# RWKV scan of a DiT kernel: the chunk inverse by block sweeps on four array tiles, with grams, loras and one product moved

## The chip, the cores and the metric

One core of one Trainium2 chip runs the whole program. The metric is the device time of one execution in microseconds (us); lower is better. A core has TensorE (PE, its weight loads are PEld), VectorE (DVE), ScalarE (ACT), GpSimd (POOL) and SyncE (SP), which here only issues DMAs.

## The reference, cut to what matters

The model has two layers. Layer 0 mixes with neighbourhood attention and a Hyena convolution, layer 1 with an RWKV-7 recurrence in both directions over 256 context tokens and 512 tokens; both have a gated feed-forward part. The change touches only the recurrence, which per head and direction is

```python
def update(s, w_t, k_t, v_t, kk_t, a_t):
    sa = jnp.einsum('ebhvk,ebhk->ebhv', s, kk_t)
    return s * w_t[..., None, :] - sa[..., :, None] * (kk_t * a_t)[..., None, :] + v_t[..., :, None] * k_t[..., None, :]
def step(s, inp):
    s = update(s, *inp[:5])
    return s, jnp.einsum('ebhvk,ebhk->ebhv', s, inp[5])
```

Here `kk` is the normalized key, `a` the gate rate (a sigmoid of a lora), `w` the decay (from another lora). After it come a group norm over each head, a bonus, a gate and the projection `w_o`.

## The kernel before

All data is fp32. The 1024 channels lie in 8 tiles of 128 (two heads each), the T = 768 tokens in 12 chunks of 64; `j` counts 6 pairs of chunks, `p` the chunk of a pair (it selects partitions 0 to 63 or 64 to 127), `h` the head, `e` the direction. Within a chunk the recurrence becomes products of 64x64 matrices. The strictly triangular gram A of decayed keys (`A_e`, masked to `AM`) gives I + A, and its inverse is needed. The 16x16 blocks on its diagonal go by DMA through DRAM into a layout of 96 partitions with one block and both directions each (SP, lines 2096 to 2137); GpSimd inverts them by 15 steps of one product and one difference (`sub`, lines 2179 and 2180), turns a copy (`turn`, 2188), and two DMAs write both to `inv_dram`. Eight DMAs load them as block-diagonal matrices `XY` (X the turned inverse, Y the inverse, both directions). GpSimd has zeroed `XY` before (2166). Then two levels double the block size: `w16, x16, y16` and `w32, y32`, five products per direction in line 2245, each followed on VectorE by a mask (`level`, 2688) or a difference (`lessen`, 2692).

```python
def squares(b, lhs, rhs):
    for j in range(6):
        for h in range(2):
            for p, pr in enumerate(H2):
                last = nc.tensor.matmul(PS[pr, b + h, 64 * j:64 * j + 64], lhs(pr, h, j), rhs(pr, h, j),
                                        start=True, stop=True)
```

Input rows and output rows are here the same half `pr`, so that two of the four 64x64 tiles of the array are in use; the grams (2259) read half `h` and write half `p`, and use four. The trace counts two records for each fp32 matmul and one for each transpose.

With the inverse come the solve (`oo_0, oo_1, oo_2`, line 2307), the chunks' transitions (`mr`, 2319 and 2332), their states (`n_e`), the gate lora and the bonus sums (`cg`), the outputs inside a chunk (`yt`), a chain of ten dependent steps over the chunks in both directions (`c`, 2385, with `st` on VectorE), the carried outputs (`ys`), the mean and variance of the norm (`mean`, `var`), its root spread back over the rows (`vr`) and the finish `f1, f2, z`.

The eight tiles run in a pipeline written out by hand: in each round, tile i is solved, tile n = i + 1 gets its features, grams and diagonal inverses, and tile c = i + 2 its normalized key and first lora. Every engine executes its own list in the order of the text; semaphores count the marks of each list (`PEM`, `DV`, `AC`, `PO`), and PSUM banks are handed on in the order of `FRONT` and `BACK`. Rounds begin while the r, k and v projections still run (line 1750; their weights are split on GpSimd, 2147 and 2149), and parts of the scan's lists are threaded between them. The front work of a tile is: tanh of the loras (2543), their halving on GpSimd (2161), a scan over the tokens (2698), two exponentials (2548, 2549), `rate` (2556), the products `kin` (2704), `ba` = kk times rate (2709) and `bt` (2713) on VectorE, then A and its mask (2730), the queries and keys (`rt` 2718, `kd` 2721, `kt` 2725), the transposes (2236), the other grams (2274, 2286) and the value grams `BV` (2298).

SP's order in a round is: lora weights of c, the 8 DMAs of the blocks of n (2106) once both directions are masked, their return (2109), the keys, queries and values of c, the gate weights, the two DMAs of the inverses (2131), the 8 loads of `XY` (2137).

## Time and profile before

| what | value |
| --- | --- |
| median of 3 runs | 2498.58 us (2491.85 to 2499.5) |
| profiled execution, its time | 2497.23 us |
| its span | 2495.4 us |
| share of the span: TensorE, VectorE, ScalarE, GpSimd | 92%, 38%, 26%, 35% |
| granted TensorE clock, mean | 0.96 of full speed |
| rounds of the scan | some 1530 to 2030 us of the span |

The profile page gives busy times by engine and by line; the trace views give the same for a stretch, with the wait that ended each idle time. Where two numbers lead a row of a timeline, they are start and length in us; a merged row has the number of instructions behind an x. A busy time of TensorE counts instructions in flight, several at a time, so that 92% isn't its capacity.

### The profile page before, as it was taken

How to read it: one execution, taken by the hardware profiler on the slowest of the kernel's cores; microseconds unless marked ns; L12 is line 12 of the kernel's file. 1: busy time of each engine (PE TensorE's matmuls, PEld its weight loads, DVE VectorE, ACT ScalarE, POOL GpSimd, SP SyncE). 2: the span in 40 equal slices, each digit the busy share in tenths (PEclk: the TensorE clock that was granted, in tenths of full speed). 3: DMA queues.
4: the chain of work that ended last, by engine and by line, in shares of the span. 5: the costliest groups of instructions: out<-in, count | busy, mean ns of one | idle time of the engine just before them, and what ended most of it. 6: DMA issues, size and time to landing. Idle time of an engine off the chain costs nothing. (4 is left out here: it accounts for less than half of the span.)

```text
span 2495.4 us, 50322 instructions
## 1 busy us (share of the span) xinstructions
PE 2289.3 (92%) x22240; PEld 1919.4 (77%) x22240; DVE 947.5 (38%) x1499; ACT 655.8 (26%) x1019; POOL 863.6 (35%) x699
## 2 busy tenths in 40 slices
PE   5999989979699999999969998999999987999997
PEld 3778855655399999999828987888888765888785
DVE  3112265980410000122397125676777524000123
ACT  4111066421410000122232133444444223011112
POOL 2222300100133434434215453333333243666562
PEclk9999999989799999999979999999999988999998
DMA  6555530001012121111212342222222121222221
GB/s 255 207 210 187 211 111 18 1 34 42 26 60 67 59 65 61 59 67 60 53 59 67 108 158 56 43 42 43 43 43 41 23 96 66 92 92 93 92 94 66
DMA packets 139265, 204.05 MB, mean 82 GB/s; under 512 B 87783, under 2 KB 97511, under 8 KB 131912
## 3 DMA queue, kind: packets, MB, share of 16 engines
q1 hardware_dynamic: 139080, 201.26, 25.0%
q8 instruction: 155, 2.54, 0.4%
q14 instruction: 30, 0.25, 0.0%
HBM read 183.93 MB, written 17.30 MB: 81 GB/s over the span
## 5 line engine op out<-in xcount | busy, mean ns | idle before, releaser
L258 POOL CAST TMP_r<-WR 128x1024 fp32r<-128x1024 f32 x120 | 126.8, 1056 | 728.2 <-DMA WR<-in_ffn_w_dram 438.4
L277 PE MATMUL PS<-H_r,TMP_r 128*128 128x384 f32 (+1 forms) x1088 | 330.2, 359 | 10.9 <-DVE Y_r L494 10.9
L277 PE MATMUL PS<-Y_r,TMP_r 128*128 128x384 f32 (+1 forms) x1088 | 330.0, 358 | 3.7 <-DVE H_r L494 3.7
L260 POOL TENSOR_TENSOR WR_r<-WR,TMP_r 128x1024 fp32r<-128x1024 f32 x120 | 289.5, 2412 | 9.6
L417 DVE TENSOR_TENSOR P<-TMP,PS 128x768 f32 (+1 forms) x44 | 36.1, 821 | 562.9 <-PE PS L277 562.9
L277 PEld LDWEIGHTS PS<-H_r,TMP_r 128*128 128x128 f32 x1088 | 202.2, 190 | 27.4 <-DVE Y_r L494 11.6
L277 PEld LDWEIGHTS PS<-Y_r,TMP_r 128*128 128x128 f32 x1088 | 201.5, 190 | 19.3 <-DVE H_r L494 4.0
L277 PE MATMUL PS<-H_r,WR_r 128*128 128x384 f32 x736 | 191.4, 341 | 0.0
L400 ACT ACTIVATE TMP<-PS 128x768 f32<-128x768 f32 (+1 forms) x44 | 31.0, 706 | 526.5 <-PE PS L277 526.5
L594 PE MATMUL PS<-H_r,TMP_r 128*128 128x384 f32 x704 | 150.8, 336 | 3.2 <-DVE H_r L632 2.2
L277 PE MATMUL PS<-Y_r,WR_r 128*128 128x512 f32 x352 | 139.4, 396 | 0.0
L277 PEld LDWEIGHTS PS<-H_r,WR_r 128*128 128x128 f32 x736 | 133.4, 189 | 0.0
L594 PEld LDWEIGHTS PS<-H_r,TMP_r 128*128 128x128 f32 x704 | 124.5, 188 | 3.8 <-DVE P L417 2.5
L1750 PE MATMUL PS<-P_r,TMP_r 128*128 128x384 f32 (+1 forms) x448 | 114.4, 348 | 5.9 <-POOL WR_r L2149 4.3
L594 PE MATMUL PS<-Y_r,TMP_r 128*128 128x512 f32 x352 | 109.7, 393 | 2.2 <-DVE Y_r L632 2.2
L270 POOL TENSOR_TENSOR WR_r<-WR,TMP_r 128x1024 fp32r<-128x1024 f32 x44 | 107.2, 2437 | 3.5
L1633 PE MATMUL PS<-H_r,TMP_r 128*128 128x384 f32 x352 | 94.7, 351 | 7.6 <-POOL WR_r L260 7.4
L268 POOL CAST TMP_r<-WR 128x1024 fp32r<-128x1024 f32 x44 | 46.7, 1061 | 153.7 <-DMA WR<-in_down_dram 153.7
L2147 POOL CAST TMP_r<-WR 128x1024 fp32r<-128x1024 f32 x24 | 42.6, 1776 | 144.2 <-DMA WR<-in_rw_w_rkv_dram 144.2
L1633 PE MATMUL PS<-H_r,WR_r 128*128 128x384 f32 x352 | 92.3, 344 | 0.0
L632 DVE TENSOR_TENSOR H_r<-P,H_r 128x768 fp32r<-128x768 f32 x44 | 44.2, 1042 | 124.2 <-ACT H_r L625 124.2
L1750 PE MATMUL PS<-P_r,WR_r 128*128 128x384 f32 (+1 forms) x320 | 91.3, 350 | 0.0
(320 smaller groups left out, 4538.3 us busy)
## 6 DMA issues: line engine op xcount, KB each, us to landing
WR<-in_ffn_w_dram SPq DMA_DIRECT2D x88, 512.0 KB, 3.5
TMP<-in_mod_w_dram SPq DMA_DIRECT2D x40, 1024.0 KB, 4.9
WR<-in_down_dram SPq DMA_DIRECT2D x44, 512.0 KB, 3.5
WR<-in_mix_w_in_dram SPq DMA_DIRECT2D x24, 512.0 KB, 7.0
WR<-in_rw_w_rkv_dram SPq DMA_DIRECT2D x24, 512.0 KB, 4.2
P<-in_mod_w_dram SPq DMA_DIRECT2D x4, 2048.0 KB, 21.7
vkr_dram<-extra SPq DMA_DIRECT2D x16, 384.0 KB, 4.8
scan_front<-vkr_dram SPq DMA_DIRECT2D x16, 384.0 KB, 4.0
```

Source lines behind the costliest of these rows:

```text
L258: nc.gpsimd.tensor_copy(hi, raw).then_inc(weights_hi, 1)
L260: nc.gpsimd.tensor_tensor(lo, raw, hi.bitcast(F32), ALU.subtract).then_inc(weights_split, 1)
L268: nc.gpsimd.tensor_copy(hi, raw).then_inc(weights_hi, 1)
L270: nc.gpsimd.tensor_tensor(lo, raw, hi.bitcast(F32), ALU.subtract).then_inc(weights_split, 1)
L277: last = nc.tensor.matmul(PS[:, bank + b, 0:h1 - h0], w, x[:, h0:h1], start=k + p == 0, stop=k == CT - 1 and p == 2)
L400: nc.scalar.activation(as_halves(GATE[:, u, 0:d.n], d.n), halves(bank, d.n), ACT.Silu)\
L417: nc.vector.tensor_tensor(as_halves(dst, d.n), as_halves(GATE[:, u, 0:d.n], d.n), halves(4 * u + 2, d.n), ALU.mult).then_inc(d.unit_free, 1)
L594: last = nc.tensor.matmul(PS[:, bank, 0:h1 - h0], w[:, at:at + 128], x[:, q % 4, h0:h1], start=k + p == 0, stop=k == FT - 1 and p == 2)
L632: nc.vector.tensor_tensor(d.lo[:, q % 4, :], P[:, q % FT, 0:d.n], d.hi[:, q % 4, :].bitcast(F32), ALU.subtract).then_inc(hid_split, 1)
L1633: last = nc.tensor.matmul(PS[:, 2 * u + b, 0:HALF], w, x[:, HALF * b:HALF * b + HALF], start=k + p == 0, stop=k == CT - 1 and p == 2)
L1750: last = nc.tensor.matmul(PS[:, kept_bank(t) + b, 0:h1 - h0], wt, x[:, k, h0:h1], start=k + p == 0, stop=k == CT - 1 and p == 2)
L2147: nc.gpsimd.tensor_copy(hi, raw).then_inc(weights_hi, 1)
```

## The change

- The inverse is no longer doubled up. The off-diagonal blocks of A are coupled with the diagonal inverses: `ta`, `tb` (directions 0 and 1) and `tx` (head 1 of both, in the other half), copied out of PSUM by ScalarE into `TL` and `TX`. Then three sweeps per direction, U = Y - T U, each a product on TensorE and one difference from PSUM on VectorE (`u1` to `u3`), give the full inverse in `UO`. GpSimd masks A to its off-diagonal blocks (`off_0, off_1`), behind `turn`.
- Sweeps, solve, value grams and turned keys use all four 64x64 tiles: head 1 reads one half and writes the other. `XY` gets a fifth part with the turned halves of head 1, by way of a new DRAM tensor `turned_dram`. It is zeroed once, not each round. The turned keys are matmuls against an identity instead of transposes.
- SP: 16 DMAs to `blk_dram` (8 after each direction's mask) instead of 8; 3 instead of 2 for the inverses; 8 loads for X, then 16 for Y and its turned copy, instead of 8 for all.
- `ba` moves from VectorE to GpSimd, before `sub`. The value grams `BV` of tile i move from the end of the previous round to between the sweeps. `l01, l11` and their tanh move from the head of a round to the end of the one before. `var`, `rec`, `vr`, `f1`, `f2`, `z` of tile i - 1 move behind the solve. A_0 stands between `u3_0` and `u3_1`, A_1 behind `oo_1`. `yt` stands behind `n_1`; the fillers of the chain slide by one place.

The core of the diff (SP, GpSimd, TensorE, then orders):

```diff
+    apart = np.stack([gram[:, 0, 0] & (s // 16 != q // 16), gram[:, 1, 0] & (s // 16 != q // 16)], 1)
+    t["blockmask"] = np.tile(apart, (2, 1, 1)).astype(f4)
...
+            (0, "ta tx tb u1_0 BV_0 u1_1 u2_0 BV_1 u2_1 u3_0"), (1, "A_0"), (0, "u3_1 oo_0 oo_1"), (1, "A_1"), (0, "oo_2"),
+            (-1, "var"), (0, "mr_0 mr_1"), (1, "kT_0"), (0, "mr_2 n_0"), (-1, "vr"), (0, "cg"), (1, "kT_1"), (0, "n_1 yt"),
+            (0, "c0_1 c1_1"), (1, "tV"), (0, "c0_2 c1_2"), (1, "tB_0"), (0, "c0_3 c1_3"), (1, "tB_1"), (0, "c0_4 c1_4"),
+            (1, "tK_0"), (0, "c0_5 c1_5"), (1, "KD_0"), (0, "c0_6 c1_6"), (1, "tK_1"), (0, "c0_7 c1_7"), (1, "CK_0"),
+            (0, "c0_8 c1_8"), (1, "KD_1"), (0, "c0_9 c1_9"), (2, "kk"), (0, "c0_10 c1_10"), (1, "CK_1"), (0, "ys"),
+            (2, "kr l00 l10"), (0, "mean"), (2, "l01 l11")))
...
+            (1, "scan_0 scan_1 kin_0"), (0, "u1_0 u1_1"), (1, "bt_0"), (0, "u2_0 u2_1"), (1, "kin_1"),
+            (0, "u3_0"), (1, "bt_1"), (0, "u3_1"), (1, "mA_0 mA_1"), (-1, "rec"),
+            (0, "m_0 r_0 m_1 r_1"), (-1, "f1 f2 z"), (1, "rt_0 kd_0"), (0, "m5_0 m5_1"), (1, "kt_0 rt_1"), (0, "n_0 bonus"),
...
+            (0, "ta"), (1, "ep_0"), (0, "tx"), (1, "en_0"), (0, "tb"), (1, "first_0 rate_0"), (0, "bv_0"),
+            (1, "ep_1 en_1 rate_1"), (0, "bv_1"), (1, "first_1 ends_0 ends_1"),
+            (0, "oo_0 oo_1 oo_2"), (-1, "groot"), (1, "kT_0"), (-1, "vwide"), (1, "acc_0"), (0, "gt"),
+            (1, "kT_1 tV tB_0 tB_1 tK_0 tK_1"), (2, "kc ksq"),
+            (2, "kroot kwide"), (0, "ys"), (2, "t00 t10"), (0, "sq"), (2, "t01 t11")))
+        PO = Marks(pool_done, ((1, "s00 s10 s01 s11 ba_0 ba_1 sub turn off_0 off_1"),))
...
+                    for e in range(2):
+                        sp.wait_ge(dve_done, DV[f"mA_{e}", n])
+                        blocks = AM[:, n % 2, e].rearrange("p h j t -> p (h j) t")
+                        for p in range(2):
+                            for b in range(4):
+                                at = 64 * p + BK * b
+                                sp.dma_start(blk_dram[e, :, p, b].rearrange("x s t -> s x t"),
+                                             blocks[at:at + BK, :, BK * b:BK * b + BK]).then_inc(blk_out, 16)
+                    sp.wait_ge(blk_out, 256 * n + 256)
...
+                        if mark == "sub":
+                            sp.dma_start(turned_dram.rearrange("e j p b s t -> (j p b) e (s t)"),
+                                         src[NBLK // 2:NBLK, :].rearrange("q (e n) -> q e n", e=2)).then_inc(inv16_out, 16)
+                    sp.wait_ge(inv16_out, 48 * n + 48)
+                    if here(i):
+                        sp.wait_ge(pe_done, PEM["tb", i])
+                    for p, b in PB:
+                        sp.dma_start(XY[64 * p + BK * b:64 * p + BK * b + BK, 0:2, :, :, BK * b:BK * b + BK]
+                                     .rearrange("s a h j t -> s (a h j) t"),
+                                     inv_dram[0:2, :, p, b].rearrange("a x s t -> s (a x) t")).then_inc(x0_in, 16)
+                    if here(i):
+                        sp.wait_ge(dve_done, DV["u3_1", i])
+                    for p, b in PB:
+                        sp.dma_start(XY[64 * p + BK * b:64 * p + BK * b + BK, 2:4, :, :, BK * b:BK * b + BK]
+                                     .rearrange("s a h j t -> s (a h j) t"),
+                                     inv_dram[2:4, :, p, b].rearrange("a x s t -> s (a x) t")).then_inc(y0_in, 16)
+                    for p, b in PB:
+                        at = 64 * (1 - p) + BK * b
+                        sp.dma_start(XY[at:at + BK, 4, :, :, BK * b:BK * b + BK].rearrange("s e j t -> s (e j) t"),
+                                     turned_dram[:, :, p, b].rearrange("e j s t -> s (e j) t")).then_inc(y0_in, 16)
...
+                pool.wait_ge(dve_done, DV["kmul", n])
+                for e in range(2):
+                    pool.wait_ge(act_done, AC[f"rate_{e}", n])
+                    PO.done(nc.gpsimd.tensor_tensor(AA[e], KK, AA[e], ALU.mult), f"ba_{e}", n)
                 if n:
-                    pool.wait_ge(pe_done, PEM["oo_2", n - 1])
-                    sub.link(nc.gpsimd.memset(XY[:, :, :, :, :].rearrange("p a h j t -> p (a h j t)"), 0.0))
-                    pool.wait_ge(inv16_out, 32 * n)
...
+                for e in range(2):
+                    PO.done(nc.gpsimd.tensor_tensor(AM[:, n % 2, e], AM[:, n % 2, e],
+                                                    LV[:, e:e + 1, :].unsqueeze(1).broadcast_to([128, 2, 6, TC]), ALU.mult),
+                            f"off_{e}", n)
...
+            def coupling(i):
...
+            def coupled(i, b, e, name):
+                for j in range(6):
+                    for h, p in HQ:
+                        last = nc.tensor.matmul(PS[H2[p ^ h], b + h, 64 * j:64 * j + 64], AM[H2[p], i % 2, e, h, j, :],
+                                                XY[H2[p], e, h, j, :], start=True, stop=True)
+                PEM.done(last, name, i)
+
+            def sweep(i, k, e):
+                name = f"u{k}_{e}"
+                b = back(name, i)
+                if k == 1:
+                    pe.wait_ge(y0_in, 256 * i + 256)
+                    pe.wait_ge(act_done, AC["tx", i])
+                    if e:
+                        pe.wait_ge(act_done, AC["tb", i])
+                else:
+                    pe.wait_ge(dve_done, DV[f"u{k - 1}_{e}", i])
+                u = {1: XY[:, 2 + e], 2: UO[:, e], 3: UE[:, e]}[k]
+                for j in range(6):
+                    for h, p in HQ:
+                        kr, orow = (H2[p], H2[p ^ h]) if k % 2 else (H2[p ^ h], H2[p])
+                        t = TL[kr, e, 0, j, :] if h == 0 else TX[kr, e, j, :] if k % 2 else TL[kr, e, 1, j, :]
+                        last = nc.tensor.matmul(PS[orow, b + h, 64 * j:64 * j + 64], t, u[kr, h, j, :],
+                                                start=True, stop=True)
+                PEM.done(last, name, i)
 
             def turned(n, e):
...
+                    coupling(i)
+                    sweep(i, 1, 0)
+                    value_gram(i, 0)
+                    sweep(i, 1, 1)
+                    sweep(i, 2, 0)
+                    value_gram(i, 1)
+                    sweep(i, 2, 1)
+                    sweep(i, 3, 0)
+                if here(n):
+                    pe.wait_ge(dve_done, DV["bt_0", n])
+                    pe.wait_ge(act_done, AC["first_0", n])
+                    gram(n, 0)
+                if here(i):
+                    sweep(i, 3, 1)
+                    pe.wait_ge(dve_done, DV["u3_0", i])
+                    pe.wait_ge(act_done, AC["bv_1", i])
+                    solve(i, "oo_0", [(0, j) for j in range(4)])
+                    pe.wait_ge(dve_done, DV["u3_1", i])
+                    solve(i, "oo_1", [(1, j) for j in range(4)])
+                if here(n):
+                    pe.wait_ge(dve_done, DV["bt_1", n])
+                    pe.wait_ge(act_done, AC["first_1", n])
+                    gram(n, 1)
                     if n == 0:
                         yield
...
+            def sweep(i, k, e):
+                name = f"u{k}_{e}"
                 v.wait_ge(pe_done, PEM[name, i])
+                if k == 1:
+                    v.wait_ge(y0_in, 256 * i + 256)
+                first = XY[:, 2 + e, 0, 0, 0:1]
...
```

## Rows read from the trace of the kernel before

**Rows 1.** The page: busy us, share of the span, instructions of each engine.

```profile
PE 2289.3 (92%) x22240; PEld 1919.4 (77%) x22240; DVE 947.5 (38%) x1499; ACT 655.8 (26%) x1019; POOL 863.6 (35%) x699
```

**Rows 2.** Timeline of VectorE, masks of the A gram: start, length, line, operands.

```profile
1500.02 0.96 DVE L2730 TENSOR_TENSOR scan_tokens<-PS,extra 128x768 f32<-128x768 f32 x1 [0.57 <-PE PS L2259]
...
1562.37 0.96 DVE L2730 TENSOR_TENSOR scan_tokens<-PS,extra 128x768 f32<-128x768 f32 x1 [0.18 <-PE PS L2259]
...
1686.59 0.96 DVE L2730 TENSOR_TENSOR scan_tokens<-PS,extra 128x768 f32<-128x768 f32 x1 [0.18 <-PE PS L2259]
...
1750.07 0.96 DVE L2730 TENSOR_TENSOR scan_tokens<-PS,extra 128x768 f32<-128x768 f32 x1 [0.18 <-PE PS L2259]
...
1870.71 0.96 DVE L2730 TENSOR_TENSOR scan_tokens<-PS,extra 128x768 f32<-128x768 f32 x1 [0.18 <-PE PS L2259]
...
1931.07 0.96 DVE L2730 TENSOR_TENSOR scan_tokens<-PS,extra 128x768 f32<-128x768 f32 x1 [0.18 <-PE PS L2259]
```

**Rows 3.** Timeline of the SP queue: issues of the blocks and their inverses.

```profile
1687.58 5.00 SPq L2106 DMA_DIRECT2D blk_dram<-scan_tokens  x8
1693.94 0.30 SPq L2109 DMA_DIRECT2D scan_small<-blk_dram  x1
...
1712.11 1.45 SPq L2131 DMA_DIRECT2D inv_dram<-scan_small  x2
1717.01 6.33 SPq L2137 DMA_DIRECT2D scan_back<-inv_dram  x8
...
1900.23 6.19 SPq L2137 DMA_DIRECT2D scan_back<-inv_dram  x8
1932.06 3.88 SPq L2106 DMA_DIRECT2D blk_dram<-scan_tokens  x8
...
1959.45 6.46 SPq L2137 DMA_DIRECT2D scan_back<-inv_dram  x8
```

**Rows 4.** Lines 2137, 2106: ns of one issue (min/median/max), first and last start.

```profile
L2137 SPq DMA_DIRECT2D scan_back<-inv_dram x64: 302/528/1975, 1532.7 to 1964.5; - x64
...
L2106 SPq DMA_DIRECT2D blk_dram<-scan_tokens x64: 303/470/1552, 1501.0 to 1935.5; - x64
```

**Rows 5.** Timeline of TensorE in three rounds; in brackets idle time and what ended it.

```profile
1726.50 4.47 PE L2245 MATMUL PS<-scan_back,scan_tokens 64*64 64x64 f32 x96 [2.24 <-DMA scan_back<-inv_dram]
...
1741.83 3.01 PE L2245 MATMUL PS<-scan_back 64*64 64x64 f32 x96
...
1747.18 1.95 PE L2307 MATMUL PS<-scan_back 64*64 64x128 f32 x32
1749.08 0.93 PE L2259 MATMUL PS<-scan_tokens,scan_front 64*64 64x64 f32 x48
1749.82 1.80 PE L2307 MATMUL PS<-scan_back 64*64 64x128 f32 x29
...
1908.96 3.02 PE L2245 MATMUL PS<-scan_back,scan_tokens 64*64 64x64 f32 x96 [0.35 <-DMA scan_back<-inv_dram]
...
1968.45 3.02 PE L2245 MATMUL PS<-scan_back,scan_tokens 64*64 64x64 f32 x96 [0.95 <-DMA scan_back<-inv_dram]
```

**Rows 6.** A stretch: length, busy PE, PEld, DVE, ACT, POOL; granted clock; DMA share; GB/s.

```profile
1728.50:1730.70 2.20, 2.20 (x48) 2.20 (x45) 0.90 (x1) 0.00 (x0) 0.90 (x2) 0.50 0.00 0
```

**Rows 7.** Timelines of GpSimd, VectorE, ScalarE (inversion), page group of line 260.

```profile
1697.16 1.07 POOL L2179 TENSOR_TENSOR scan_small<-scan_small 96x56 f32<-96x56 f32 x1
...
1710.70 0.28 POOL L2179 TENSOR_TENSOR scan_small<-scan_small 96x56 f32<-96x56 f32 x1
...
1697.14 0.95 DVE L2721 TENSOR_TENSOR scan_front<-scan_front 128x768 f32<-128x768 f32 x1
...
1710.86 1.28 ACT L2632 ACT_TABLE_LOAD   x1
...
L260 POOL TENSOR_TENSOR WR_r<-WR,TMP_r 128x1024 fp32r<-128x1024 f32 x120 | 289.5, 2412 | 9.6
```

**Rows 8.** Timeline of GpSimd in the last projections: the last weight split.

```profile
1494.84 2.93 POOL L2149 TENSOR_TENSOR WR_r<-WR,TMP_r 128x1024 fp32r<-128x1024 f32 x1
```

More of the change, by code:

```diff
@@ L2013, in hybrid_dit_kernel @@
                       "CK_0": (DV, "mL_0"), "KD_1": (DV, "mD_1"), "CK_1": (DV, "mL_1"), "kk": (AC, "kroot"),
-                      "kr": (DV, "kmul"), "vr": (DV, "f1"), "BV_0": (AC, "bv_0"), "BV_1": (AC, "bv_1")}
-        BACK = "w16_0 w16_1 x16_0 y16_0 x16_1 y16_1 w32_0 w32_1 y32_0 y32_1 oo_0 oo_1 oo_2 mr_0 mr_1 mr_2 n_0 yt n_1".split()
-        BACK_FREE = {"oo_0": (AC, "oo_0"), "oo_1": (AC, "oo_1"), "oo_2": (AC, "oo_2"), "mr_0": (DV, "r_0"),
+                      "kr": (DV, "kmul"), "var": (AC, "groot"), "vr": (DV, "f1"), "BV_0": (AC, "bv_0"), "BV_1": (AC, "bv_1")}
+        BACK = "ta tx tb u1_0 u1_1 u2_0 u2_1 u3_0 u3_1 oo_0 oo_1 oo_2 mr_0 mr_1 mr_2 n_0 n_1 yt".split()
+        BACK_FREE = {"ta": (AC, "ta"), "tx": (AC, "tx"), "tb": (AC, "tb"), "oo_0": (AC, "oo_0"), "oo_1": (AC, "oo_1"), "oo_2": (AC, "oo_2"), "mr_0": (DV, "r_0"),
                      "mr_1": (DV, "r_1"), "mr_2": (DV, "m5_1")}
@@ L2055, in projections_sp @@
                     next(scan)
+        PB = [(p, b) for p in range(2) for b in range(TC // BK)]
         def scan_sp(sp):
@@ L2252, in gram @@
+            def turned(n, e):
+                name = f"kT_{e}"
+                b = front(name, n)
+                for j in range(6):
+                    for h, q in HQ:
+                        t = slice(128 * j + 64 * q, 128 * j + 64 * q + 64)
+                        last = nc.tensor.matmul(PS[H2[q ^ h], b + h, 64 * j:64 * j + 64], KIN[e][H2[h], t], IDENT2[H2[h], :],
+                                                start=True, stop=True)
+                PEM.done(last, name, n)
             def gram(n, e):
@@ L2442, in scan_pe @@
                     solve(i, "oo_2", [(e, j) for e in range(2) for j in (4, 5)])
+                if here(i - 1):
+                    b = front("var", i - 1)
+                    pe.wait_ge(act_done, AC["sq", i - 1])
+                    PEM.done(turned_sums(b, FIN, 4), "var", i - 1)
+                if here(i):
                     transition(i, 0)
@@ L2449, in scan_pe @@
                     states(i, 0)
+                if here(i - 1):
+                    b = front("vr", i - 1)
+                    pe.wait_ge(act_done, AC["vwide", i - 1])
+                    for j in range(4):
+                        last = nc.tensor.transpose(PS[:, b, 128 * j:128 * j + 128], FIN[:, 128 * j:128 * j + 128], ident[:, :])
+                    PEM.done(last, "vr", i - 1)
+                if here(i):
                     b = front("cg", i)
@@ L2665, in scan_act @@
                         yield
+                if here(i):
+                    act.wait_ge(dve_done, DV["cen", i])
+                    AC.done(nc.scalar.activation(FIN, YS, ACT.Square), "sq", i)
+                if here(c):
+                    for e in range(2):
+                        tangent(c, e, 1)
         def scan_dve(v):
```

332 lines of the change are left out of this document (141 added, 191 removed), and 17 rows, old and new, of tables (AC, DV, PEM).

## Prediction

> **What bounds the kernel now.** I read the page's totals first. TensorE is busy 92% of the span [rows 1], which suggests that work taken from it is time won. The views by stage say otherwise for the scan. The second mask of the A gram, the last VectorE step before the blocks leave for DRAM, ends at 1563.33, 1687.55, 1751.03, 1871.67 and 1932.03 us [rows 2]. Six rounds take 1932.03 - 1563.33 = 368.7 us, so one takes 61.45 us. I then followed one loop through the queues, in three legs. Call the end of that mask M, the first issue of the loads of the inverted blocks S, and the first block product P.
> - Leg 1, M to S: 8 DMAs to DRAM, one back, 16x16 inversion on GpSimd, 2 DMAs out. 1687.55 to 1717.01 is 29.5 us, 1871.67 to 1900.23 is 28.6, 1932.03 to 1959.45 is 27.4 [rows 2, 3].
> - Leg 2, S to P: 8 load DMAs and their landing. 1717.01 to 1726.50 is 9.5 us, 1900.23 to 1908.96 is 8.7, 1959.45 to 1968.45 is 9.0 [rows 3, 5].
> - Leg 3, P to M: the ten products, the solve and the A grams. 1726.50 to 1751.03 is 24.5 us, 1908.96 to 1932.03 is 23.1 [rows 2, 5].
>
> TensorE waits for these loads, 2.24 us in one round and 0.35 in another [rows 5]. So the loop of DMA, GpSimd and DMA already ends last in the rounds, by little, and TensorE's own list of work is just shorter. A saving counts only where it shortens a leg, and every transfer added in a leg counts in full.
>
> **What the change takes from TensorE.** One 24-matmul product (48 records) takes half of 3.01 us, 1.5 us, on two tiles, against 0.74 us on four (A gram: 1749.08 to the next group at 1749.82, its length of 0.93 less the overlap) [rows 5]. Before: 10 products, 15.0 us. After: two coupling products and six sweeps on four tiles plus one coupling on two, 8 x 0.75 + 1.5 = 7.5 us. The value grams save 2 x 0.75, and the solve, 1.9 us for each of three [rows 5], should halve: 2.8 us. Together some 12 us a round, 90 us in eight. I don't count it so, as leg 1 and leg 2 don't contain it.
>
> **Leg 3 after the change.** It now starts at the first sweep (P'), which waits for the second batch of loads. Between P' and M VectorE has u1_0, u1_1, bt_0, u2_0, u2_1, kin_1, u3_0, bt_1, u3_1 in this order. Each of these is like a mask of 0.95 us that starts 0.87 us after its predecessor when nothing waits. First result at 1.05 us, a gap of 0.5 before u1_1 (a value gram sits between the two sweeps), nine operations of 0.87: u3_1 ends at 9.4. Then one solve on four tiles (0.9), an A gram (0.95 with its tail) and its mask (0.95), with the hand-overs: 3.0. That is 12.4 us at full clock. The base product on GpSimd (some 1.8 us, three quarters of the 2.41 us of a subtraction over 1024 columns [rows 7]) runs behind ScalarE's rate_1, from about 5 to 7 us after P', and bt_1 wants it at 7.7; in the model it is just hidden, and it costs up to 1.8 us if it isn't.
>
> The clock comes on top. After the idle 2.24 us the granted clock of a later stretch is 0.50 (the 1.2 GHz level) [rows 6], and the 96 records that took 3.01 us took 4.47 [rows 5]. After the change TensorE has 3 us of coupling to do between the first batch and the second, which are some 9 us apart (below). So it idles 4 to 6 us just before P' in every round, and I expect the first products at half clock: u1_1 is some 2 us later. Leg 3 = 14.4 us, between 12.4 and 20 (all 14 groups of 0.75 to 0.9 us at half clock, TensorE then being the bound), against a mean of 61.45 - 28.8 - 9.1 = 23.5: -9.1 us.
>
> **Leg 2 after the change.** The load of 8 DMAs (768 pieces of 64 B each) becomes 24: 8 of 384 pieces, then 16 (8 of 384, 8 of 192), all from SyncE's one queue. The 8 DMAs of 384 pieces to DRAM have a median of 470 ns each, those of 768 pieces 528 [rows 4]: the price is that of the issue, not of the bytes. Without stalls 8 took 3.88 us, 0.49 each [rows 3], so 24 cost some 12.0 us, and 0.7 to 2 us of stalls (before, 8 took 3.88 to 5.00 and 5.20 to 6.46 us [rows 3]). Landing after the last issue was 2.5 to 3.1 us (1723.34 to 1726.50, 1965.91 to 1968.45 [rows 3, 5]). S to P' = 12.0 + 1.0 + 2.7 = 15.7 us, between 15.0 and 17.5: +6.6 us. The copy of the turned blocks to DRAM is issued in the 1.07 us in which GpSimd turns the others, and I cost it at nothing; if the landing waits for it, 0.5 us.
>
> **Leg 1 after the change.** The blocks leave in 16 DMAs of half the size, 8 behind each mask. 16 x 0.49 + 0.4 = 8.1 us from the first mask, which ends about 2.05 us before M (a solve and a gram lie between). Last issue at M + 6.1, before at M + 4.5 (3.88 to 5.00 us of issues): +1.6, between +0.7 and +2.5. The inversion meets VectorE. A GpSimd step of 56 columns takes 0.28 us, and 1.07 us where it starts together with a VectorE product of two SBUF operands of 0.95 us [rows 7]. Four such products lie in it now (kd_1, kt_1, acc_1, accr), and the step shown loses 0.8 us. After the change VectorE stands before f1, which waits for vr, now behind mr_2 and n_0 on TensorE; rec waits for a root that has a table load of 1.28 us [rows 7] in front. So rt, kd, kt of both directions slide by 3 to 4 us under the inversion: seven instead of four. At an estimated 0.6 us each (0.8 is the shown one, a full overlap), +1.7 us, between 0 and 2.5.
>
> The Trainium skill, SBUF — State Buffer, section "Who interferes with whom", has the same as a rule: a VectorE instruction with two SBUF inputs and a GpSimd one that reads SBUF exclude each other for the whole instruction, one with a single SBUF input doesn't. The trace agrees for the step of 1.07 us; by the rule the sweeps, which subtract PSUM from SBUF, are free of it, and moving ba to GpSimd puts two new instructions among those that collide.
>
> The memset of the blocks on GpSimd goes (it was hidden before the DMA came back), the masks off_0 and off_1 come behind the turn and end before the first batch lands.
>
> **Round, and ends.** -9.1 + 6.6 + 1.6 + 1.7 = +0.8 us a round, x 6 = +5. TensorE, VectorE and ScalarE have room: TensorE reaches the coupling at about M + 38, when the first batch lands, and has 4 us or more left after it.
>
> The first round starts later. There GpSimd still splits weights (until 1494.84 + 2.93 = 1497.8 [rows 8]) and only then may form ba_0 and ba_1, which VectorE had done by itself. So bt_0, both grams and the masks wait: ba_0 until 1499.6, bt_0 until 1500.6 to 1501.5, the second mask ends at 1504 to 1505 instead of 1500.98 [rows 2]: +4.0 us, and +0.8 for its loop. The last round has no front work and keeps the loop's +0.8, with var and vr (1.6 us) in its open: +2.4. Sum: 5 + 4.8 + 2.4 = +12.2 us. The profiled execution took 2497.23 us around its span of 2495.4, 1.35 us under the median of the three runs, 2498.58. From the median: about 2510 us.
>
> **The rivals.**
> - Everything beside the loop at its good bound (0.30): full clock in the sweeps (-2.0), no more collisions than now (-1.7), no stalls in the issues (-0.7). Then a round is 3.6 us shorter than now, x 6 = -22, the first +0.6, the last -1.6: 2476, and half of it gives 2490. For it: rounds with 0.35 us of idle time kept the full clock. Against it: the two batches on one queue leave a hole that doesn't close.
> - The half clock holds through the sweeps (0.10). TensorE works only three quarters of them at VectorE's pace. Leg 3 is then 20 us, +5.6 us in eight rounds: 2510 + 42 = 2552. It decides as soon as the clock comes back more than 7 us after P'. The Trainium skill, TensorE: Matmul & The Clock Gate, Part 1, says that throttled is the resting state and activity lifts it, which speaks for this rival more than the trace does, where it came back within 5 us of the first product.
> - TensorE is the bound and the loads aren't (0.05): 12 us in eight rounds, 2405 us. Against it: its waits for the loads in rows 5.
> - The four tiles don't overlap in the sweeps as in the grams (0.05): 6 x 0.75 + 1.5 us more, of which VectorE hides half, +3 us a round: 2534.
>
> **How the numbers follow.** The case described has 0.50, with 2494 to 2525 of its own from the bounds of leg 2 and leg 1. Within 0.3% (7.5 us, about what can be told here) is 2491 to 2506. Faster: the first rival mostly (0.22) and the third, 0.05, and 0.03 of the main case: 0.30. Same: 0.08 of the first rival and 0.17 of the main case: 0.25. Slower: 0.45. The range leaves out the third rival and the far part of the second, and reaches down to the first: 2474 to 2536.
>
> **What would show it.** Right: the distance from the first load issue to the first sweep is 15 to 17 us; a row of idle TensorE time ended by a DMA from inv_dram or the turned copy, 4 to 6 us long, in each round, and the granted clock at 0.5 behind it; first to last issue to blk_dram 8 us; from the return DMA to the first issue of the inverses some 20 us instead of 18.2 (1693.94 to 1712.11 [rows 3]); the first pair of masks ends near 1505. Wrong: no wait for a DMA before the sweeps, a round under 59 us with TensorE busy throughout, or a loop in which another wait (ba_1 on GpSimd, vr on VectorE) ends last.

## Result and profile after the change

Median of four runs 2521.97 us (2520.6 to 2526.71) against 2495.22 us (2487.57 to 2499.5) for the kernel before on the same chip: ratio 1.0099, 95% interval 1.0063 to 1.0135. The change makes the kernel some 25 us slower. The forecast was 2510 us, slower, in a range of 2474 to 2536; it was built on a median of 2498.58 us, so it stood for +11.4 us, and the measured slowdown is over twice that. The profiled execution took 2522.66 us around its span of 2520.7. Line numbers of rows are from here on those of the kernel that the row belongs to.

The page of the kernel after, its totals and the queue that brings the instructions of TensorE (packets, MB):

```profile
span 2520.7 us, 51123 instructions
PE 2217.6 (88%) x22528; PEld 1845.8 (73%) x22528; DVE 915.1 (36%) x1451; ACT 669.3 (27%) x1027; POOL 908.6 (36%) x724
...
q8 instruction: 158, 2.59, 0.4%
```

TensorE's busy share fell from 92% [rows 1] to 88%: the work was taken away, and the time wasn't. The second masks of the A gram (they answer to rows 2) in VectorE's timeline, kernel after; as in the prediction M is the end of such a mask, S the first issue of the loads behind it and P the first product that uses them:

```profile
1499.96 0.96 DVE L2805 TENSOR_TENSOR scan_tokens<-PS,extra 128x768 f32<-128x768 f32 x1 [0.77 <-PE PS L2322]
...
1567.40 0.96 DVE L2805 TENSOR_TENSOR scan_tokens<-PS,extra 128x768 f32<-128x768 f32 x1 [1.65 <-PE PS L2322]
...
1629.58 0.96 DVE L2805 TENSOR_TENSOR scan_tokens<-PS,extra 128x768 f32<-128x768 f32 x1 [1.88 <-PE PS L2322]
...
1952.27 0.96 DVE L2805 TENSOR_TENSOR scan_tokens<-PS,extra 128x768 f32<-128x768 f32 x1 [1.98 <-PE PS L2322]
```

Six rounds take 1952.27 - 1567.40 = 384.9 us, one 64.15 us, against 61.45: +2.7 us where the prediction had +0.8. The three legs of the loop, as means over the same six rounds, read from the issues on SP's queue, the first products and the ends of the masks:

| leg | before | forecast | after | one load, 8 DMAs out, sums early (below) |
| --- | --- | --- | --- | --- |
| M to S (mask to first load issue) | 28.8 | 32.1 | 32.3 | 29.2 |
| of it: M to the return DMA / from it to the inverses | 6.8 / 18.0 | - | 9.5 / 18.8 | 7.3 / 18.1 |
| S to P (to the first product or sweep) | 8.9 | 15.7 | 15.2 | 13.8 |
| P to M | 23.7 | 14.4 | 16.7 | 17.1 |
| round | 61.45 | 62.3 | 64.15 | 60.1 |

SP's queue in one round, kernel after (start, length of the merged issues; answers to rows 3):

```profile
1631.89 6.97 SPq L2109 DMA_DIRECT2D blk_dram<-scan_tokens  x10
1640.05 0.30 SPq L2112 DMA_DIRECT2D scan_small<-blk_dram  x1
...
1658.94 0.32 SPq L2134 DMA_DIRECT2D inv_dram<-scan_small  x1
...
1662.41 4.25 SPq L2143 DMA_DIRECT2D scan_back<-inv_dram  x8
1666.70 4.03 SPq L2149 DMA_DIRECT2D scan_back<-inv_dram  x8
1670.78 4.94 SPq L2154 DMA_DIRECT2D scan_back<-turned_dram  x8
```

The mask of this round ends at 1630.54. The return DMA goes out 9.5 us later, and the 24 loads take 13.3 us. The first sweep follows at 1677.38, 15.0 us behind the first load issue. So legs 1 and 2 are where the forecast put them. Leg 3 isn't. TensorE in that leg, the same round (waits in brackets):

```profile
1677.38 1.25 PE L2301 MATMUL PS<-scan_back 64*64 64x64 f32 x48 [2.23 <-DMA scan_back<-turned_dram]
1678.38 1.52 PE L2360 MATMUL PS<-scan_tokens,scan_front 64*64 64x64 f32 x48
1679.66 1.50 PE L2301 MATMUL PS<-scan_back 64*64 64x64 f32 x46
...
1682.94 0.66 PE L2301 MATMUL PS<-scan_small,scan_back 64*64 64x64 f32 x29
1685.28 0.50 PE L2301 MATMUL PS<-scan_small,scan_back 64*64 64x64 f32 x18 [1.68 <-issue]
...
1687.03 0.39 PE L2301 MATMUL PS<-scan_back 64*64 64x64 f32 x9
1689.22 0.74 PE L2301 MATMUL PS<-scan_back 64*64 64x64 f32 x35 [1.80 <-issue]
```

TensorE stands still for 1.68 and 1.80 us in the middle of a sweep's product, after 29 of its 48 records in one case and 11 in the other, where no semaphore is waited for. "issue" says only that. The waits of TensorE from 1560 to 1960 us (total us, times, longest), kernel after:

```profile
PE PS L2301 <- DMA scan_back<-turned_dram: 15.4, 6, 3.8
PE PS L2301 <- issue: 13.5, 10, 2.1
...
PE PS L2369 <- issue: 5.0, 5, 1.7
PE PS L2322 <- issue: 4.0, 3, 2.0
PE PS L2360 <- issue: 2.8, 2, 1.8
```

The sweeps, the solve, the A grams and the value grams lose 25.3 us to "issue" in this stretch. 21.3 us of it lie between P and M of the six rounds, 3.6 us a round. Before the change the same view has 1.4 us for each of two lines (2228 and 2342) and nothing in the products. This is a term that the prediction doesn't have.

The places of these stops speak for their cause. Counted in matmuls and weight loads from P at 1677.38, TensorE stops after 285, 539, 791 and 1045 instructions, 252 to 254 apart; in the other rounds too the stops of a leg lie 252 to 254 apart or twice that. Two kernels further down, the one with one load and the one with two products back on VectorE, issue the same list on TensorE at other times; they stop in this round after the same 285, 539, 791 and 1045.

### The profile page after: what moved, and what is told of

The parts are those of the page before. It is cut to its first block and busy times, and to the rows that moved or that the text cites. A ratio compares the mean times of both kernels' runs of the same rounds, so it can differ in the third digit from the quotient of the medians.

```text
span 2520.7 us, 51123 instructions
## 1 busy us (share of the span) xinstructions
PE 2217.6 (88%) x22528; PEld 1845.8 (73%) x22528; DVE 915.1 (36%) x1451; ACT 669.3 (27%) x1027; POOL 908.6 (36%) x724
## 3 DMA queue, kind: packets, MB, share of 16 engines
q8 instruction: 158, 2.59, 0.4%
## 5 line engine op out<-in xcount | busy, mean ns | idle before, releaser
L2198 POOL TENSOR_TENSOR scan_small<-scan_small 96x30 f32<-96x30 f32 (+7 forms) x120 | 53.5, 446 | 167.4 <-DMA scan_small<-blk_dram 158.7
```

Of the source, the lines that this page charges most:

```text
L2198: sub.link(nc.gpsimd.tensor_tensor(prod, coef, done, ALU.mult))
```

## Experiments

The ratio is to the kernel before, whose runs lie between those of each set; the kernel after has 1.0099. Three theories stand for leg 3 (P to M). F (feed): TensorE's instructions come in at a bounded pace, and four-tile products use them up faster than that. V: VectorE's chain of nine operations sets the leg. K: the half clock behind the idle time costs it.

**One long run of products.** The first coupling product is issued eight times in a row:

```diff
             def coupled(i, b, e, name):
-                for j in range(6):
+                for j in (8 if name == "ta" else 1) * list(range(6)):
```

> The changed kernel with the first coupling product (24 matmuls, 96 instructions with their weight loads, four tiles) issued eight times in a row, to measure the pace of a long run by itself. Theory F (feed): the first 250 to 450 instructions, already there, go at 7.5 ns each, then the row goes on in bursts with idle time ended by 'issue', at 256 instructions per 3.6 us: the eight groups (768 instructions) take 8.5 to 10 us, 1.4 us for each later group. Rival: the idle times in the sweeps come from the hand-overs with VectorE, or from banks, and not from the instructions; a row without hand-overs then runs through at 0.75 us a group, 6.0 us in all.

TensorE's timeline in this kernel, where the row begins:

```profile
1693.12 2.13 PE L2282 MATMUL PS<-scan_back,scan_tokens 64*64 64x64 f32 x129
1695.64 2.09 PE L2282 MATMUL PS<-scan_back,scan_tokens 64*64 64x64 f32 x128 [0.39 <-issue]
1699.38 2.09 PE L2282 MATMUL PS<-scan_back,scan_tokens 64*64 64x64 f32 x127 [1.65 <-issue]
```

One run of this kernel took 2584.56 us. The bursts have 129, 128 and 127 records, each with its weight load beside it: about 256 instructions. Together they are the eight groups, 8.35 us in all, just under what F had. From one burst to the next it is 1699.38 - 1695.64 = 3.74 us, of which 2.09 are work; the next product starts at 1702.74, another 3.36 us on. The page's 158 packets of 2.59 MB are 16.4 KB each, 64 bytes for each of 256 instructions. In the trace such packets start at 1693.40, 1696.69 and 1700.43 us and take 0.9 to 1.1 us; the next burst begins 1.3 to 1.6 us after each has landed, and the following packet starts 1.05 us after that burst has begun. So the pace is that of the instruction queue, 256 per 3.36 to 3.74 us or 13.1 to 14.6 ns each, and with no hand-over in the row the rival is out. Four tiles consume 256 in 2.09 us; two tiles took 1.5 us for 96 instructions [rows 5], 15.6 ns each, just under the feed's pace, and the products of the kernel before show no such stop. Little had been fetched ahead: the first stop comes after one burst. The Trainium skill, Advanced Engine Details and Errata, section "ISA Cache", puts a cache line at 16KB or 256 instructions; the bursts agree with it.

**The value grams twice.** 192 instructions more in leg 3, without another wait:

```diff
-                for j in range(6):
+                for j in 2 * list(range(6)):
                     for h, p in HQ:
                         last = nc.tensor.matmul(... KM[H2[p], e, h, j, :], VTT[H2[p], j, H2[h]], ...)
```

> The changed kernel with the matmuls of both value grams issued twice in place (same operands, same banks, the result is the same). Theory F: 192 more instructions in the leg from first sweep to second mask at 14 to 15 ns each, +2.8 us a round, 16.7 becomes 19.5, the kernel +20 us: 2542. Rivals V and K: TensorE has 1.5 us more work at 0.75 us a group in a leg in which VectorE waits for it only at the ends, 0 to +1 us a round: 2522 to 2529.

Ratio 1.0194 (1.0167 to 1.022), +24 us over the kernel after. P to M is 19.44 us, +2.74; the forecast of F was +2.8. V and K allowed a third of that.

**The value grams ahead of the first sweep.**

```diff
                     coupling(i)
+                    value_gram(i, 0)
+                    value_gram(i, 1)
                     sweep(i, 1, 0)
-                    value_gram(i, 0)
                     sweep(i, 1, 1)
                     sweep(i, 2, 0)
-                    value_gram(i, 1)
```

> The changed kernel with both value grams (24 small matmuls each) moved from between the sweeps to the place ahead of the first sweep, where TensorE waits for the loads. Theory F (feed): in the sweeps TensorE gets its instructions at no more than 256 per 3.6 us (the distance of the 16 KB packets of its instruction queue), so each group of 24 matmuls costs 1.4 us there, tiles or not, and the leg from first sweep to second mask (16.7 us) is set by some 1090 instructions. It then loses 192 of them: 13.9 us, a round 61.3 to 61.6 instead of 64.15, the kernel some 2502 us, and the idle rows ended by 'issue' in the leg shrink from 4 to under 2.5 us. Rival V (VectorE's chain of nine operations plus the half clock): the value grams lie under VectorE's work, only the gap ahead of u1_1 goes, 0.5 us a round: 2518 us. Rival K (clock): the hole is filled, the clock stays full, -2 us a round: 2508 us, with the idle 'issue' rows unchanged.

Ratio 1.0065 (1.0042 to 1.0088), 8 us under the kernel after. P to M is 15.25, -1.45, half of what F had, S to P grew by 0.4, and the "issue" time between P and M fell from 3.6 to 2.4 us a round, just under the 2.5 of F. F counted each instruction alike. But instructions are fetched while TensorE waits in the hole, and the value grams now consume those: the first stop in the leg comes 19 to 207 instructions after P in four of the six rounds, and in the changed kernel 261 to 457 in five of six. In the round shown above they come after 95, 347 and 599 instructions, the changed kernel's places less the 192 that were moved (285, 539, 791). The total, 8 us less, is nearer to what V and K had for it (4 and 14) than to F's 20; alone, this run fits none of the three theories well.

**Filler in the hole.** The value gram's matmuls issued twice more ahead of the first sweep, and nobody reads them:

```diff
                     coupling(i)
+                    value_gram(i, 0, extra=2)
                     sweep(i, 1, 0)
```

> The changed kernel with the matmuls of the first value gram issued twice more in the hole ahead of the first sweep (1.5 to 3 us of work that nobody reads, the value grams stay where they are too). It fills the idle time but takes nothing from the leg. Theory K: the clock stays full in the sweeps, the leg from first sweep to second mask loses 2 us of its 16.7: 2508 us. Theory F: the leg is set by the instructions that come in, so the clock buys under 0.5 us, and the filler may hold the first sweep by up to 0.5: 2518 to 2526 us.

Ratio 1.0138 (1.0115 to 1.0162), slower by 10 us, beyond what F allowed too; in the profile P to M is 17.1, +0.4. The filler also uses up instructions that had been fetched in the hole, so that this run changes two things at once. The clock over the leg was 0.81 in two of six rounds (17.6 and 18.2 us) and full in four (17.3, 15.9, 15.4 and 18.2, mean 16.7). So the full clock didn't shorten the leg of 16.7 us. K falls with the next kernel, which keeps the clock without filler.

**One load in place of two.**

```diff
                     for p, b in PB:
-                        sp.dma_start(XY[..., 0:2, :, :, ...], inv_dram[0:2, :, p, b] ...).then_inc(x0_in, 16)
-                    ...
-                        sp.dma_start(XY[..., 2:4, :, :, ...], inv_dram[2:4, :, p, b] ...).then_inc(y0_in, 16)
+                        sp.dma_start(XY[..., 0:4, :, :, ...], inv_dram[0:4, :, p, b] ...).then_inc(x0_in, 16)
```

> The changed kernel with the two batches of loads from inv_dram made one: 8 DMAs of 768 pieces instead of 8 + 8 of 384, then the 8 turned ones; 16 issues instead of 24. If the loads set the first sweep (the prediction's leg 2): first issue to first sweep 15.2 becomes 11.2 us (8 x 0.49 less, 8 x 0.04 more for the larger pieces), the round -3.9 us, the kernel -27 us: 2495. If TensorE's own list is right behind (it came to the coupling 45 us after the mask, 2.3 us after the first batch had landed, and the coupling takes 3.5): the round -1.5 to -2.5 us, the kernel 2505 to 2511, with no row of idle TensorE time ended by a load before the sweeps. If the loads don't matter: 2522.

Ratio 1.005 (1.0032 to 1.0069), 12 us under the kernel after; a round is 61.54 us. S to P fell to 13.4 only, not to 11.2: the wait for the loads is gone, and TensorE comes to the coupling 41 us after the mask in this kernel as in the changed one. So its own list is next, 2 us behind the loads. The stretches from first sweep to mask by rounds, kernel with one load (length, busy us with records by engine, granted clock behind POOL's):

```profile
1611.80:1628.00 16.20, 11.48 (x579) 10.50 (x579) 10.81 (x12) 8.65 (x15) 4.26 (x4) 1.00 0.06 8
1672.90:1689.50 16.60, 11.45 (x578) 10.56 (x579) 10.65 (x12) 8.61 (x15) 4.45 (x4) 1.00 0.06 8
1734.50:1752.20 17.70, 12.40 (x575) 11.56 (x576) 10.83 (x12) 8.49 (x14) 4.25 (x4) 0.90 0.05 6
```

and two rounds of the kernel after:

```profile
1677.40:1694.70 17.30, 12.97 (x579) 12.04 (x579) 9.96 (x11) 7.20 (x12) 4.40 (x4) 0.90 0.06 11
1741.30:1758.00 16.70, 10.08 (x551) 9.25 (x550) 10.14 (x11) 6.99 (x11) 4.26 (x4) 1.00 0.04 8
```

At a clock of 1.00 the leg is still 16.2 and 16.6 us. The 579 + 579 instructions in it are 15.2 to 16.9 us at 13.1 to 14.6 ns. The clock costs little where it is down: the four such rounds of the kernel after have 17.0 us on average, the two others 16.1. The place of the stops differs from round to round, so rounds of the same number should be compared: over the five kernels with this list on TensorE (30 rounds) a microsecond at half clock goes with 0.13 us more (standard error 0.06), 0.4 us for 3 us of it.

**Eight DMAs to blk_dram in place of 16**, behind the second mask, as before the change.

```diff
-                    for e in range(2):
-                        sp.wait_ge(dve_done, DV[f"mA_{e}", n])
-                        blocks = AM[:, n % 2, e].rearrange("p h j t -> p (h j) t")
+                    sp.wait_ge(dve_done, DV["mA_1", n])
+                    blocks = AM[:, n % 2].rearrange("p e h j t -> p (e h j) t")
```

> The changed kernel with the blocks leaving in 8 DMAs behind the second mask, as before the change, in place of 16. If the loop of DMA, GpSimd and DMA ends last (prediction): mask to return DMA 9.5 becomes 6.8 us, the round -2.7 us, 61.4 us, the kernel -19 us: 2503. If TensorE's list from mask to coupling (41.4 us) is next behind: the first sweep can't come earlier than 45.1 us after the mask, as in the kernel with one load, the round -2.3 us: 2506. If the additional 8 DMAs lie under the first mask's lead and cost nothing: 2522.

Ratio 1.0053 (1.0031 to 1.0075), 11 us under the kernel after; in the profiles, a round of 63.25 us, -0.9. The return DMA goes out 2.5 us earlier (7.0 after the mask), but the inversion takes 20.15 instead of 18.8 us: it starts earlier and meets more of VectorE's products. Half of the gain is given back there; none of the three cases named had that. The rest of what is missing against +2.7 is in S to P and P to M, +0.3 together.

**One load and eight DMAs together.**

> The changed kernel with one load (16 load DMAs in place of 24) and 8 DMAs to blk_dram in place of 16. Loop theory: both gains add, -1.8 to -3.9 and -2.7, a round of 58 to 59.5 us: 2475 to 2485. TensorE-list theory: the gain of one load alone (61.54 us a round) is all there is, as TensorE comes to the coupling 41 us after the mask and to the first sweep 4 us later whatever the loads do: round 61.2 to 61.7 us, the kernel 2505 to 2511, mask to coupling 41, mask to first sweep 45.

Ratio 1.0009 (0.9995 to 1.0024): the same time as before the change. The round is 61.50, that of one load alone, as the list theory had it. In the whole kernel the two together are still 10 us better than one load: in the profiles the first round is 4.1 us shorter and the end behind the last mask 2.7.

**Sums early.** On top, the variance sums, their transposes and f1 go back among the sweeps, f2 and z before the transitions:

```diff
-            (0, "ta tx tb u1_0 BV_0 u1_1 u2_0 BV_1 u2_1 u3_0"), (1, "A_0"), (0, "u3_1 oo_0 oo_1"), (1, "A_1"), (0, "oo_2"),
-            (-1, "var"), (0, "mr_0 mr_1"), (1, "kT_0"), (0, "mr_2 n_0"), (-1, "vr"), (0, "cg"), (1, "kT_1"), (0, "n_1 yt"),
+            (0, "ta tx tb"), (-1, "var"), (0, "u1_0 BV_0 u1_1 u2_0"), (-1, "vr"), (0, "BV_1 u2_1 u3_0"), (1, "A_0"), ...
+            (0, "mr_0 mr_1"), (1, "kT_0"), (0, "mr_2 n_0 cg"), (1, "kT_1"), (0, "n_1 yt"),
```

> The kernel e6_two, and the variance sums, their transposes and the three VectorE steps behind them (f1, f2, z of the round before) moved ahead, among the sweeps, where they were before the change; in the changed kernel they stand between the solve and the chain. TensorE-list theory: the chain starts 15 instead of 17.8 us after the mask, TensorE comes to the coupling at 38.4 instead of 41.4, the round falls by 2 to 3 us (12 more instructions and 1.7 us of work come into the sweeps' leg, up to +1): 59 to 60 us, the kernel 2480 to 2495, faster than before the change. If the chain start doesn't matter: as e6_two.

Ratio 0.9967 (0.9949 to 0.9986): faster than before the change. TensorE comes to the coupling 38.6 us after the mask instead of 40.4, the round is 60.1, just beyond the range of 59 to 60, and the end behind the last mask is 5.1 us shorter than in the two together. P to M didn't shrink (17.15 us), the gain lies ahead of P. The inversion shows the reason for part of it. GpSimd's steps in seven inversions (count, busy us, mean ns; first the differences, then the products), in the kernel after, the two together, and this one:

```profile
L2199 POOL TENSOR_TENSOR scan_small<-scan_small 96x30 f32<-96x30 f32 (+7 forms) x105 | 50.9, 485 | 8.2
L2198 POOL TENSOR_TENSOR scan_small<-scan_small 96x30 f32<-96x30 f32 (+7 forms) x105 | 46.2, 440 | 151.0 <-DMA scan_small<-blk_dram 143.3
```

```profile
L2194 POOL TENSOR_TENSOR scan_small<-scan_small 96x30 f32<-96x30 f32 (+7 forms) x105 | 54.2, 516 | 8.2
L2193 POOL TENSOR_TENSOR scan_small<-scan_small 96x30 f32<-96x30 f32 (+7 forms) x105 | 50.7, 483 | 134.5 <-DMA scan_small<-blk_dram 126.9
```

```profile
L2194 POOL TENSOR_TENSOR scan_small<-scan_small 96x30 f32<-96x30 f32 (+7 forms) x105 | 46.2, 440 | 8.2
L2193 POOL TENSOR_TENSOR scan_small<-scan_small 96x30 f32<-96x30 f32 (+7 forms) x105 | 43.2, 411 | 121.9 <-DMA scan_small<-blk_dram 114.2
```

An inversion has 15 products and differences: 15 x (925 - 851) ns = 1.1 us less than in the kernel after and 2.2 less than in the two together, with the same instructions on GpSimd. Between the last two kernels only orders differ. VectorE's products of two SBUF operands that fall into an inversion go with it: 2.4 us of them before the change (a pair of steps takes 874 ns), 4.0 in the kernel after (925), 5.8 in the two together (999) and 2.1 here (851). The Trainium skill, SBUF — State Buffer, section "Who interferes with whom", has as a rule that a VectorE instruction with two SBUF inputs contends with a GpSimd instruction that reads SBUF; these numbers agree with it.

**Products of key and rate back on VectorE**, in the changed kernel:

```diff
-                    PO.done(nc.gpsimd.tensor_tensor(AA[e], KK, AA[e], ALU.mult), f"ba_{e}", n)
...
+                DV.done(nc.vector.tensor_tensor(AA[e], KK, AA[e], ALU.mult), f"ba_{e}", n)
```

> The changed kernel with the two products of normalized key and rate back on VectorE. The prediction put +4.0 us on the first pair of masks for their wait behind the last weight split on GpSimd, and nothing on the later rounds. So the first second mask 3.5 to 5 us earlier and the rounds unchanged (two operations of 0.87 us more on VectorE in the leg of the sweeps, where VectorE waits for TensorE for 5 us): 2517 to 2518 us. If VectorE's chain bounds the leg: +1.7 us a round, 2530 us. If the wait was hidden: 2522.

Ratio 1.0067 (1.0049 to 1.0085), 8 us under the kernel after; the six rounds are unchanged (64.4), the first is 3.1 us shorter. What stands ahead of the first A gram in the kernel after, on GpSimd, VectorE and TensorE:

```profile
1489.88 2.34 POOL L2166 TENSOR_TENSOR WR_r<-WR,TMP_r 128x1024 fp32r<-128x1024 f32 x1
1492.18 3.56 POOL L2184 TENSOR_TENSOR scan_front<-scan_front 128x768 f32<-128x768 f32 x2
```

```profile
1494.09 2.47 DVE L2788 TENSOR_TENSOR scan_front<-scan_front 128x768 f32<-128x768 f32 x1 [12.07 <-POOL scan_front L2184]
```

```profile
1496.61 1.56 PE L2322 MATMUL PS<-scan_tokens,scan_front 64*64 64x64 f32 x48 [7.07 <-DVE scan_front L2788]
```

From the first projection matmul to the second mask of tile 0 it is 182.1 us before the change, 187.4 after and 181.1 here. VectorE waited 12.07 us for GpSimd, and its `bt_0` then took 2.47 us instead of 0.95, as it ran beside `ba_1`. That is the term of +4.0, measured at +5.3 against the kernel before and at +6.3 by taking the move back.

**The best of the edits.** Sums early, and the two products on VectorE:

> The kernel e7_early and, on top, the two products of key and rate back on VectorE. If the gain in the first round (3.7 us less in the whole kernel with that edit alone) adds: 2489 to 2491 us, ratio to before 0.995. If VectorE, which has f1 and two more products in the sweeps' leg, becomes its bound: +1 to +1.7 us a round, 2500 us and more.

2480.81 us, ratio 0.992 (0.9905 to 0.9934), better than forecast. It is 20 us faster than the kernel before. VectorE is busy 13.3 of the 16.6 us of leg 3, against 10.0 of 16.7 in the kernel after, and the leg isn't longer for it.

**Value grams ahead, there.**

> The kernel e10_best with both value grams ahead of the first sweep. In the changed kernel this gave 1.5 us a round. Theory: with one load there is no hole left ahead of the sweeps (TensorE comes there last), and TensorE's whole list with its instructions sets the round, so that the move shortens the leg behind the first sweep by 1.5 us and lengthens the one ahead by as much: as e10_best within 3 us, the leg from first sweep to second mask 15.5 and from mask to first sweep 44.5. If the loads still end last: another -1 to -1.5 us a round, 2480 us.

Ratio 0.9964 (0.995 to 0.9978), 11 us slower than without it, where 3 were allowed. P to M is 15.0 (15.5 forecast), -1.6, but mask to first sweep went from 43.3 to 46.6, not to 44.5. 192 instructions at 14.6 ns are 2.8 of them. So here each instruction ahead of the sweeps is paid in full, where in the changed kernel it lay in the hole. The leg behind gains less than F would have it (-1.6 of 2.8), and its rows show another limit: "issue" is down to 0.1 us a round from 2.1, and TensorE waits for results of VectorE and ScalarE instead, as in this round:

```profile
1682.68 0.93 PE L2292 MATMUL PS<-scan_back 64*64 64x64 f32 x48 [0.76 <-DVE scan_back L2761]
1685.00 0.93 PE L2313 MATMUL PS<-scan_tokens,scan_front 64*64 64x64 f32 x48 [1.39 <-ACT scan_tokens L2606]
...
1688.65 1.10 PE L2360 MATMUL PS<-scan_back,scan_small 64*64 64x128 f32 x32 [1.15 <-DVE scan_small L2761]
```

VectorE is busy 13.1 of the 15.0 us. So with the feed out of the way the leg is still 15.0 us in this kernel, which has some 3 us more on VectorE than the changed one. By these rows the hand-overs with VectorE and ScalarE are the next limit (V in part); no run took them apart.

**The kernel before with 16 loads** of 384 pieces in place of 8 of 768:

```diff
-                            sp.dma_start(XY[at:at + BK, :, :, :, BK * b:BK * b + BK]...,
-                                         inv_dram[:, :, p, b]...).then_inc(xy_in, 16)
+                            for half in range(0, 4, 2):
+                                sp.dma_start(XY[at:at + BK, half:half + 2, :, :, BK * b:BK * b + BK]...,
+                                             inv_dram[half:half + 2, :, p, b]...).then_inc(xy_in, 16)
```

> The kernel before the change with its 8 load DMAs of 768 pieces made 16 of 384, nothing else. The prediction's first step was that the loop of DMA, GpSimd and DMA ends last in its rounds and that the price is that of the issues: 8 x 0.49 - 8 x 0.04 = +3.6 us from first issue to first product (8.9 becomes 12.5) and the round +3.6 us in seven rounds, +25 us: 2525. If TensorE's work bounded the rounds (busy 92% of the span): 0 to +1.5 us a round, under 2508.

Ratio 1.0081 (1.0063 to 1.0099), 2522.13 us. First to last issue grew from 5.1 to 8.75 us, the +3.6 forecast; the landing behind the last issue fell from 3.8 to 2.7, so that the first product came 2.5 us later. The round grew by 2.9; of it 0.6 are in leg 3, where the granted clock was 0.94 instead of 0.98. TensorE's wait for these loads in six rounds is here

```profile
PE PS L2247 <- DMA scan_back<-inv_dram: 14.3, 6, 3.7
```

against 4.3 us before. The same bytes in twice the DMAs cost the time: in the kernel before, the loop of DMA and GpSimd did end last, at a TensorE busy 92%.

## Why the prediction was right, and where it wasn't

- **The loop of three legs bounds the rounds** [rows 2, 3, 5]: right. The kernel before with 16 loads shows it. After the change TensorE comes to the coupling at M + 41.4, not M + 38, and its list is only 2 us behind the loop (the kernel with one load), which the prediction had at 4 us and more.
- **Leg 2**, 15.7 us: 15.2 measured, and 15 to 17 us was named as the sign. The price by issue [rows 4] held.
- **Leg 1**, +3.3: +3.5, but by two errors that cancel. The return DMA is 2.7 us later, not 1.6: first to last issue of the 16 took 8.1 to 10.9 us, not 8.1. The collisions cost 15 x (925 - 874) ns = 0.8 us, not 1.7, so that the inversion takes 18.8 us and not the 20 named as a sign. With the earlier return of the kernel with 8 DMAs they cost 2.1 us.
- **Leg 3**, 14.4 us: 16.7. This is the step that failed. Its 12.4 us at full clock took the four-tile product at the 0.74 us of a single A gram [rows 5]. One group of 96 instructions runs at that pace; eight in a row took 8.35 us and go on at 1.3 to 1.4 us each, as their instructions don't come faster. At full clock the leg is 16.2 us, +3.8. The 2 us put on the half clock were too many: it was down in four of six rounds, which were 0.9 us longer than the others, and the wait for loads before it was 2.6 us a round (15.4 in six), not 4 to 6. The net is +2.3 us; with +0.2 in leg 1 and -0.5 in leg 2 it makes the error of 1.9 us in a round.
- **TensorE's saving**, 12 us a round counted at nothing: right in the sum, for an incomplete reason. The part of it in leg 3 couldn't be had from tiles: its 1160 instructions need 15.2 to 16.9 us at the pace at which they arrive.
- **First pair of masks**, +4.0: +5.3 against the first projection. In absolute time they stand at 1500.92, not 1504 to 1505, as this execution came to the projections 5.3 us earlier (first of their matmuls at 1313.54 against 1318.86), in code that is the same.
- **First round**, +0.8: +5.1 (67.4 against 62.35 us), missed. In it the second of the last grams now stands behind the key's sums, and VectorE's maximum of those sums behind the masks of that gram:

```profile
1533.22 0.69 DVE L2824 TENSOR_TENSOR scan_tokens<-PS,extra 128x512 f32<-128x512 f32 x1 [4.27 <-PE PS L2349]
1533.82 0.41 DVE L2826 TENSOR_TENSOR scan_front<-PS,extra 128x256 f32<-128x256 f32 x1
1534.16 2.70 DVE L2956 TENSOR_SCALAR scan_small<-scan_small 128x12 f32<-128x12 f32 x1
```

  The last row is an operation of 12 columns. It ran beside a product of GpSimd's and took 2.70 us; in the kernel with the products on VectorE it took 0.21. TensorE then waits 4.98 us for the key's root and comes to the coupling 47.4 us after the mask. Part of this is taken apart by a run: in the kernel with 8 DMAs to `blk_dram` the operation took 0.40 us, TensorE came to the coupling at 44.5 us, and the first round was 63.4 us. So the collision is worth 2.3 to 2.9 us of the 5.1; the rest is put down to the order, which no run tested.
- **Last round**, +2.4: from the last mask to the end of the span it is 4.1 us longer.
- **Sum.** Forecast 5 + 4.8 + 2.4 = 12.2 us; measured +16.2 in six rounds, +5.3, +5.1 and +4.1, less the 5.3 us by which this execution reached the projections earlier: 25.4, the difference of the spans (2520.7 - 2495.4 = 25.3).
- **Range.** 2521.97 lies inside it, in part by luck. The bounds of the case described, 2494 to 2525, were made for legs 1 and 2, which came out near their forecasts, and the room above them for the half clock and for tiles that don't overlap. None of these brought the time; a term that nobody had named did.
- **Rivals.** The half clock throughout (2552; its own 5.6 us in eight rounds are 45, so 2555) is out. Everything at its good bound (2476) needed full clock, no stalls and no collisions: the kernel with one load has the full clock in five of six rounds, and its leg is 16.5 us. That rival was built on the same 12.4 us, so that its other good bounds couldn't bring its time. TensorE as the bound at 2405 us took all 12 us of its saving as real, which the feed excludes. Four tiles that don't overlap in the sweeps (2534) came nearest in size, +2.3 us a round in leg 3 against +3: they overlap, 2.1 us for 256 instructions, but between bursts they wait.

## What to carry to other kernels

Count instructions as well as time: a small fp32 matmul here is two matmul and two weight-load instructions, and a long row of them on four tiles got no more than 256 instructions per 3.4 to 3.7 us. A pace read from one short group, with its instructions already there, mustn't be multiplied by ten. Where a loop of DMAs ends last, as here, look at the number of issues before the work of the engines, and look at what an earlier or later step will run beside: the same inversion took 18 or 20 us by VectorE's order alone.

## What wasn't expected of the hardware

- TensorE's instructions arrive in packets of 16 KB, 256 at a time, 3.36 and 3.74 us apart in the long run; at four tiles it is through with them in 2.1 us and stands for 1.3 to 1.7 us once what had been fetched ahead is used up. The profile shows that only as idle time with "issue" in the middle of a group.
- The half clock over 3.0 to 6.8 us of the leg cost under 1 us; the likely reason is that TensorE waits for instructions at either clock.
- An operation of 12 columns on VectorE took 2.70 us beside a product of GpSimd's and 0.21 without, and held up TensorE in the first round.
- Splitting 8 loads into 16 with the same bytes shortens the landing of the last one by 1.1 us (3.8 to 2.7), which gives back a third of the price of the issues.
